# A hybrid decoder step on one core: reordering the first weight groups and the end of the kernel

### What is the reference?

```python
def _layer(h, s0, swa_fn, norm_g, w_in, w_gate_up, b_gate, gla_norm, w_out):
    u = _rmsnorm(h, norm_g)
    gla, g_gate, (sq, sk, sv), s_gate = _project(u, w_in, w_gate_up, b_gate)   # 1024 -> 2832 columns
    o_gla, S = _gla_branch(*gla, s0, gla_norm)      # S_t = diag(a_t) S_{t-1} + k_t v_t^T, o_t = q_t S_t
    o_swa, k_new, v_new = swa_fn(sq, sk, sv)        # softmax over 128 keys and one sink logit per head
    h = h + _merge(o_gla, g_gate, o_swa, s_gate, w_out)   # silu gates, then 1024 -> 1024
    return h, S, k_new, v_new

hp, S_p, k_p, v_p = _layer(hp, zeros, swa_prompt, ...)       # hp: (1, 2048, 1024)
hs, S_s, k_s, v_s = _layer(hs, state_gla, swa_sample, ...)   # hs: (8, 1, 1024), state (8, 4, 64, 128)
y_prompt, y_sample = _rmsnorm(hp, norm_f), _rmsnorm(hs, norm_f)
```

### What was edited?

- Head: the low split of the first weight groups, tile 1's norm and the keys and values of tile 0 get another order on VectorE; `proj(Tile(0), "sklow")` stands ahead of `gram(2)`; the sum for the gate weight's scale is taken with group 5 rather than the last, and the scale itself two groups earlier.
- End, sample: the state is loaded in the last iteration but one, into `xq` and `xT`. Its decay product, the spread-out keys (`s_km`) and the two query layouts are now GpSimd's; the PSUM copies of keys, values and low gate are ScalarE's. VectorE adds an outer product to the state in one instruction of 512 columns rather than four of 128. Scores for 8 tokens are one accumulated bank of 64 rows, with one softmax pass.
- End, order: the sample's outer products and scores stand ahead of the last tile's turn of its output rows, the state output (`s_gla_out`) ahead of the first output half, and `s_out_proj` between the two halves. The last tile's second half, norm and store are last.

```diff
-                  [("bc", "dve"), ("gqk", "act"), ("sq", "act"), ("sklow", "dve"), ("gv", "dve"), ("low", "act"),
-                   ("gates", "act"), ("z", "dve"), ("kt", "dve"), ("kv0", "dve"), ("kv1", "dve"), ("sc0", "dve"),
-                   ("sc1", "dve"), ("kv2", "dve"), ("kv3", "dve"), ("pT", "dve"), ("pv", "dve"), ("o", "dve"),
-                   ("ss", "dve"), ("y", "dve"), ("hs", "dve")],
+                  [("bc", "dve"), ("gqk", "act"), ("kt", "act"), ("sklow", "act"), ("gv", "act"), ("low", "act"),
+                   ("z", "dve"), ("gates", "act"), ("sq", "act"), ("kv0", "dve"), ("kv1", "dve"), ("sc", "act"),
+                   ("kv2", "dve"), ("kv3", "dve"), ("pT", "dve"), ("o", "dve"), ("pv", "dve"), ("ss", "dve"),
+                   ("y", "dve"), ("hs", "dve")],
...
-        s_state = wpart(NS * FT * DV).rearrange("p (b f c) -> p b f c", b=NS, f=FT)
+        s_states_at = [xq[:, :].rearrange("p (b f c) -> p b f c", b=NS // 2, f=FT),
+                       xT[:, :, :].rearrange("p d c -> p (d c)").rearrange("p (b f c) -> p b f c", b=NS // 2, f=FT)]
+        s_early = u_hi[:, 1].rearrange("p d c -> p (d c)").bitcast(F32)
+        s_kt = s_early[0:NS, 0:HG * DK]
+        s_z = s_early[:, 256:352].rearrange("p (s f b) -> p s f b", s=6, f=FT)
+        s_q2 = s_early[:, 352:384].rearrange("p (f b h) -> p f b h", f=FT, b=NS)
...
+            load_xq(Tile(1))
             load_w(2)
-            load_x(Tile(1))
+            load_xT(Tile(1))
             load_w(3)
...
+                if t.n == NT - 2:
+                    act_u.wait(sp, "ssq", t + 2)
+                    sp.dma_start(s_states_at[0], state_d[:, 0:NS // 2]).then_inc(state_in, 16)
+                    dve_u.wait(sp, "lo", t + 2)
+                    sp.dma_start(s_states_at[1], state_d[:, NS // 2:NS]).then_inc(state_in, 16)
...
+            after(sp, "dve_out")
+            sp.dma_start(ys_d, s_y).then_inc(tail_out, 16)
             dve_o.wait(sp, "y", t)
             sp.dma_start(y_d[bass.ds(t.n, 1)].rearrange("a p c -> (a p) c"), xres).then_inc(y_out, 16)
-            after(sp, "dve_out")
-            sp.dma_start(ys_d, s_y).then_inc(tail_out, 16)
...
-                if i == NG - 1:
+                if i == 5:
...
-            def s_scores(i):
-                bank = s_begin(f"sc{i}")
-                after(pe, "dve_qs")
-                for b in range(4):
-                    mm = nc.tensor.matmul(bank[0:8, b * P:b * P + P], s_qs[:, 4 * i + b, :], s_kT[:, 4 * i + b, :],
-                                          start=True, stop=True)
+            def s_scores():
+
+                bank = s_begin("sc")
+                pj.wait_freed(pe, "sq", S)
+                after(pe, "dve_kT")
+                for b in range(NS):
+                    mm = nc.tensor.matmul(bank[0:NS * 8, 0:P], s_qs[:, NS * 8 * b:NS * 8 * (b + 1)], s_kT[:, b, :],
+                                          start=b == 0, stop=b == NS - 1)
                 mm.then_inc(pj.full, 1)
...
             bound(0)
             gram(1)
             bound(1)
+            proj(Tile(0), "sklow")
+            bc(Tile(1))
             gram(2)
-            proj(Tile(0), "sklow")
             bound(2)
-            proj(Tile(0), "gqk", between={1: [(gram, 3)], 2: [(bc, Tile(1))]})
+            proj(Tile(0), "gqk", between={1: [(gram, 3)]})
             bound(3)
...
             proj(S, "gqk")
             scores(t, 0)
-            proj(S, "sq")
+            s_turn_keys()
             proj(S, "sklow")
+            proj(S, "gv", 4)
             turn_probs(t, 0)
             turn_probs(t, 1)
             scores(t, 1)
-            proj(S, "gv")
+            proj_rest(S, "gv", 4)
             s_turn_low()
             values(t, 0)
+            values(t, 1)
+            s_gate_up()
             proj(S, "gates")
-            values(t, 1)
+            leaf_scores(t)
             turn_probs(t, 2)
             turn_probs(t, 3)
-            s_gate_up()
-            leaf_scores(t)
+            proj(S, "sq")
+            level_scores(t, "L1", 0)
+            level_scores(t, "L2", 2)
             values(t, 2)
-            level_scores(t, "L1", 0)
             values(t, 3)
-            level_scores(t, "L2", 2)
-            s_turn_keys()
             turn_keys(t)
             gla_out(t)
             state_update(t)
             s_outer(0)
             s_outer(1)
+            s_scores()
+            s_outer(2)
+            s_outer(3)
             turn_out(t, 0)
             turn_out(t, 1)
-            s_scores(0)
-            s_scores(1)
-            out_proj(t, 0)
-            s_outer(2)
-            s_outer(3)
             s_turn_probs()
+            s_gla_out()
             s_values()
-            s_gla_out()
+            out_proj(t, 0, 0, 2)
             s_sum("ss", "dve_sq", s_on[:, 0, :])
-            out_proj(t, 1)
+            out_proj(t, 0, 2)
             s_out_proj()
+            out_proj(t, 1, 0, 5)
             s_sum("hs", "dve_hsum", s_hn[:, 0, :])
+            out_proj(t, 1, 5)
...
             take_qk(S)
+            s_take_kt()
             probs(t, 0)
             probs(t, 1)
-            take_sq(S)
+            s_take_kv()
             final_root(t + -1)
             probs_hi(t, 0)
             probs_hi(t, 1)
+            take_gv(S)
+            s_low()
             probs(t, 2)
             probs(t, 3)
-            s_low()
+            sink_term(t)
+            s_log_gate()
+            s_decay()
+            s_take_gates()
             probs_hi(t, 2)
             probs_hi(t, 3)
-            sink_term(t)
-            s_take_gates()
+            take_sq(S)
             take_kst(t)
-            s_log_gate()
             head_norm(t)
-            s_decay()
+            s_probs()
             take_out(t, 0)
             take_out(t, 1)
-            s_probs()
             s_rsqrt(s_on[:, 1, :], s_on[:, 2, :], s_on[:, 3, :], "ss", ["oln"])
+            s_rsqrt(s_hn[:, 1, :], s_hn[:, 2, :], s_hn[:, 3, :], "hs", ["hln"])
             final_square(t)
             final_root(t)
-            s_rsqrt(s_hn[:, 1, :], s_hn[:, 2, :], s_hn[:, 3, :], "hs", ["hln"])
...
-            def s_take_keys():
-
-                pj.wait_full(dve, "kt", S)
-                s_freed(V.tensor_copy(s_kt, pj.bank("kt", S)[0:NS, 0:HG * DK]))
-                pj.wait_freed(dve, "kt", S)
-                s_done(V.tensor_tensor(s_km, bcast(s_kt, 1, NS), bcast(ident[0:NS, 0:NS], 2, HG * DK), ALU.mult))
-
-            def s_queries():
-
-                s_done(V.memset(s_q2, 0.0))
-                after(dve, "dve_qz")
-                for h in range(2):
-                    r = h * DK
-                    q = V.tensor_copy(s_q2[r:r + DK, :, :, h], gq[r:r + DK, S.p, :, 0:NS])
-                s_done(q)
...
             def s_states(r):
 
-                if r == 0:
-                    dve.wait_ge(state_in, 16)
-                    after(dve, "act_a")
+                after(dve, "pool_sa")
                 pj.wait_full(dve, f"kv{r}", S)
-                for b in range(2):
-                    for f in range(FT):
-                        s = s_state[:, 2 * r + b, f, :]
-                        c = (2 * b + f) * DV
-                        up = V.scalar_tensor_tensor(out=s, in0=s, scalar=s_z[:, 4, f, 2 * r + b:2 * r + b + 1],
-                                                    in1=pj.bank(f"kv{r}", S)[:, c:c + DV], op0=ALU.mult, op1=ALU.add)
-                s_freed(up)
+                s = s_states_at[r // 2][:, 2 * (r % 2):2 * (r % 2) + 2].rearrange("p b f c -> p (b f c)")
+                s_freed(V.tensor_tensor(s, s, pj.bank(f"kv{r}", S)[:, :], ALU.add))
...
             split_u(Tile(0))
-            for i in range(NG):
+            lo_w(0, 0)
+            square_sum(1)
+            lo_w(0, 1)
+            mean_square(Tile(1))
+            scale_w(1)
+            norm_x(Tile(1))
+            lo_w(1, 0)
+            take_kv(Tile(0))
+            square_sum(2)
+            lo_w(1, 1)
+            scale_w(2)
+            scale_u(Tile(1))
+            lo_w(2, 0)
+            square_sum(3)
+            lo_w(2, 1)
+            scale_w(3)
+            split_u(Tile(1))
+            split_v(Tile(0))
+            for i in range(3, NG):
...
-                if i == NG - 2:
+                if i == 4:
...
             iterations(dve, body)
             t = Tile(NT - 1)
+            dve.wait_ge(s_sink_in, 16 * NS)
+            s_done(V.tensor_scalar(s_sink[:, 1:2], s_sink[:, 0:1], -1.0, None, ALU.mult))
             row_max(t, 0)
             row_max(t, 1)
+            final_mean(t + -1)
+            factors(t)
             take_pt(t, 0)
             take_pt(t, 1)
-            final_scale(t + -1)
-            take_kv(S)
-            V.tensor_scalar(vdiff[:, :], vf[:, t.p, :], inv[:, 2:3], 1.0 / V_UNIT, ALU.mult, ALU.mult
-                            ).then_inc(v_last, 1)
             row_max(t, 2)
             row_max(t, 3)
-            take_gv(S)
+            s_take_z()
+            final_scale(t + -1)
+            denominators(t)
```

(138 more changed lines are left out.)

78 lines of the change are left out of this document (33 added, 45 removed), and 2 rows, old and new, of the table smp.

### Where does the old version spend its time?

How to read it: one execution, slowest core, us unless ns; L and a number is a source line. 1 busy time by engine, 2 the same in 40 slices (tenths; PEclk the granted TensorE clock), 3 DMA queues, 4 the chain that set the end, 5 groups by cost and what they waited for, 6 DMA issues and landing times.

```text
span 924.0 us, 22438 instructions
## 1 busy us (share of the span) xinstructions
PE 890.3 (96%) x9073; PEld 625.4 (68%) x9073; DVE 696.8 (75%) x2252; ACT 382.0 (41%) x1001; POOL 64.9 (7%) x107
## 2 busy tenths in 40 slices
PE   8797999999999999999999999999999999999877
PEld 6786567585857676675858576766767585856755
DVE  5798686878777787868777777778686878777563
ACT  4455443535343343435353534435343535342311
POOL 0004010101000010101010100101010101000000
PEclk7898999999999999999999999999999999998776
DMA  9921002011020202020200102020202011010320
GB/s 373 365 92 70 1 1 93 1 45 49 6 87 2 92 1 93 2 93 1 82 12 24 70 2 92 2 92 2 93 1 93 1 41 53 7 45 18 113 114 25
DMA packets 15286, 56.55 MB, mean 61 GB/s; under 512 B 3601, under 2 KB 5065, under 8 KB 13904
## 3 DMA queue, kind: packets, MB, share of 16 engines
q1 hardware_dynamic: 14896, 55.05, 15.6%
q10 hardware_dynamic: 288, 0.07, 0.0%
HBM read 44.33 MB, written 10.78 MB: 60 GB/s over the span
## 4 chain that ended last, share of the span: by engine, by line
PE 91%; DVE 6%; issue 1%; DMA 1%; POOL 1%; ACT 0%; SPq 0%; DVEq 0%; ACTq 0%
PE bank L553 25%; PE bank L554 24%; PE bank L555 24%; PE bank L746 3%; PE bank L660 2%; PE bank L607 2%; PE bank L793 2%; PE bank L672 2%; PE bank L766 1%; PE bank L770 1%; PE bank L732 1%; PE bank L781 1%; DMA w_out_hi<-in_w 1%; PE bank L879 1%; POOL w_gate_up_hi_hi_lo L2045 1%
## 5 line engine op out<-in xcount | busy, mean ns | idle before, releaser
L553 PE MATMUL bank<-u_hi,w_in_hi_lo 128*128 128x128 f16 (+1 forms) x1288 | 212.1, 216 | 6.7 <-DVE w_in_hi_lo L1688 5.1
L554 PE MATMUL bank<-u_lo,w_in_hi_lo 128*128 128x128 f16 (+1 forms) x1288 | 211.7, 216 | 0.0
L555 PE MATMUL bank<-u_hi,w_in_hi_lo 128*128 128x128 f16 (+1 forms) x1288 | 211.6, 216 | 0.0
L554 PE MATMUL bank<-w_in_hi_lo,u_hi 128*128 128x512 f16 (+3 forms) x528 | 175.8, 341 | 0.0
L555 PE MATMUL bank<-w_in_hi_lo,u_lo 128*128 128x512 f16 (+3 forms) x528 | 175.8, 341 | 0.0
L553 PE MATMUL bank<-w_in_hi_lo,u_hi 128*128 128x512 f16 (+3 forms) x528 | 175.5, 342 | 0.0
L553 PEld LDWEIGHTS bank<-u_hi,w_in_hi_lo 128*128 128x128 f16 x1288 | 125.4, 100 | 19.7 <-issue 13.2
L554 PEld LDWEIGHTS bank<-u_lo,w_in_hi_lo 128*128 128x128 f16 x1288 | 125.2, 100 | 0.2
L555 PEld LDWEIGHTS bank<-u_hi,w_in_hi_lo 128*128 128x128 f16 x1288 | 125.2, 99 | 0.0
L553 PE MATMUL bank<-w_out_hi,ogT_hi 128*128 128x512 f16 x256 | 97.8, 382 | 0.0
L554 PE MATMUL bank<-w_out_lo,ogT_hi 128*128 128x512 f16 x256 | 97.8, 382 | 0.0
(11 more groups left out here) (293 smaller groups left out, 1749.5 us busy)
## 6 DMA issues: line engine op xcount, KB each, us to landing
xT<-in_xT SPq DMA_DIRECT2D x16, 512.0 KB, 4.8
x_rows<-in_xq SPq DMA_DIRECT2D x16, 512.0 KB
flex<-in_w SPq DMA_DIRECT2D x4, 2048.0 KB, 10.9
flex<-in_xq SPq DMA_DIRECT2D x16, 512.0 KB, 3.9
out_y<-flex SPq DMA_DIRECT2D x16, 512.0 KB, 2.6
w_out_lo<-in_w SPq DMA_DIRECT2D x2, 2048.0 KB, 11.0
w_out_hi<-in_w SPq DMA_DIRECT2D x1, 2048.0 KB, 9.4
w_out_hi<-in_w SPq DMA_DIRECT2D x1, 1088.0 KB, 7.2
```

Source lines behind the costliest of these rows:

```text
L553: nc.tensor.matmul(out, a_hi, b_hi, start=start and i == 0, stop=False)
L554: nc.tensor.matmul(out, a_hi, b_lo, start=False, stop=False)
L555: mm = nc.tensor.matmul(out, a_lo, b_hi, start=False, stop=stop and i == last)
```

### How fast was the old version?

| what | value |
|---|---|
| the time, median of 3 runs | 923.99 us |
| the profiled execution, its own time | 925.82 us |
| its span | 924.0 us |
| TensorE (PE) busy | 890.3 us, 96% |
| VectorE (DVE) busy | 696.8 us, 75% |
| ScalarE (ACT) busy | 382.0 us, 41% |
| GpSimd (POOL) busy | 64.9 us, 7% |
| chain that ended last, share of TensorE | 91% |
| chain, share of VectorE | 6% |

### Did it help?

Run time stayed within half a per cent, down by 0.46%.

The changed kernel takes 920.83 us, the median of 6 runs (920.1 to 921.99), beside 924.17 us for the kernel before (6 runs, 923.54 to 926.31). The ratio is 0.9954, with a 95% interval from 0.9932 to 0.9976: faster by 0.46%, or 3.3 us between the medians. The forecast was 914 us.

The account below looks back on a forecast made before the run. TensorE was taken as the bound through the iterations, with gains only where it waits in head and end: 923.99 - 4.5 (head) - 5 (filled wait) - 2 (softmax, norm) + 1.5 (closing) = 914 us, 8 chances in 10 for 906.5 to 919.5 us.

Parts of the forecast that it names:

- The head: First 110 us: earlier first-group split and gate weight's scale save half of TensorE's 5.1 and 4.8 us waits, 4.5 us.
- The end: After the iterations: about 5 us and 2 us of waits saved, against about 1.5 us more from ending with the prompt.
- The saved waits: End: scores and two outer products fill about 5 us of the 5.57 us wait; softmax and norm give about 2 us.
- Ending with the prompt: Kernel's close: prompt's norm and 512 KB store, 2.6 us to landing, replace the sample's short chain, about 1.5 us more.
- the sum's assumption that it stays the same: End: the sum has terms for waits and the closing chain, none for a change in TensorE's own busy time.
- outer products near 877 us: End: GpSimd's decay takes about 4 us and the keys another 4, so the outer products start near 877 us.
- GpSimd's serial chain: End: decay then spread keys finish late, turn 8 us late, about 927 us; slower by over 0.2% given 0.05.
- comes hardly earlier: End, last turn of the output rows: hardly earlier, since outer products start near 877 us; no size given.

### Why was the prediction wrong: the head held, the end did not?

What was measured is a gain of 3.3 us (924.17 to 920.83 us), and its main cause is the head, the new order in which the first weight groups are split and the gate weight's scale is taken. With the head's part alone the kernel was faster by 0.53% (0.35 to 0.72%), with the end's part alone by 0.07% (between 0.21% faster and 0.08% slower). The prediction was 914 us, 10 us faster, with 4.5 us from the head and 5.5 us from the end.

- **The head, forecast at 4.5 us, about half of the 9.9 us that TensorE waited there for VectorE and GpSimd: right.** Alone it brought 4.9 us (0.53% of 925.36 us). GpSimd's step on the gates of the last tile but one, a mark just ahead of the end, came 4.05 us earlier in the traces of before and after. The reason given, that VectorE has the same work and only half comes through, held as well: with the gate weight's scale alone moved ahead the 4.8 us wait went, a 3.1 us wait for VectorE appeared, and 1.6 us were left. The larger part, 3.6 us, came from the new order of the low splits, tile 1's norm and the first keys. That it would be half and not a third or two thirds was a guess, worked out from nothing, and its closeness is partly luck.
- **The end, forecast at 5.5 us: this is the step that failed.** It was the sum of 7 us that shorter waits of TensorE should save (5 us of scores and outer products filling the 5.57 us wait ahead of the turned rows, 2 us in the softmax and the norm) and 1.5 us that ending with the prompt's norm and store should cost. Alone, the end was worth 0.6 us. Both terms were mis-sized: the first came to 3.5 to 3.9 us, the second to 3.6 to 4.4 us.
- **The saved waits, 7 us forecast.** The 5.57 us wait went, but new waits of 1.13 us (until VectorE has added an outer product to the state), 1.00 us (until ScalarE has read the scores) and 2.05 us (the softmax, which VectorE does behind the copies of the turned rows) took part of its place. TensorE's waits ahead of its last output product fell from 9.5 to 5.6 us, 3.9 us. The runs agree: with the head alone the kernel took 920.72 us, and with the head and the whole end but for its closing order 917.22 us, 3.5 us less (3.8 us by the ratios).
- **Ending with the prompt, 1.5 us forecast.** With the closing order alone turned back (the prompt's second half, norm and store first, the sample's output product, norm and store last) the changed kernel took 917.22 us, 0.94% faster than before rather than 0.46%. So this order costs 3.6 us between the medians, 4.4 us by the ratios, each of which is known to about 2 us. In the traces it is 1.9 us of closing chain (7.6 us behind the last output product rather than 5.7 us), 2.2 us of TensorE's busy time at a lower granted clock (19.22 us at 0.76 rather than 17.00 us at 0.90) and 0.5 us of idle. The prediction counted the chain alone and took a product's duration as fixed.
- **TensorE's own time against the kernel before.** Over the whole end the sum's assumption that it stays the same held in the traces: 70.6 us busy before, 70.4 us after. The last wide half took 7.5 us behind the sample's narrow products instead of 5.2 us at 0.216 us a product, but the one of before took 7.05 us behind the state output, and earlier work of the end ran at a higher level than before. What the closing order did was to throw away TensorE time that the rest of the end had won.
- **GpSimd.** The prediction put the outer products near 877 us, behind 4 us of decay and 4 us of spread keys. Each had that length (3.8 and 3.76 us), but the state was already loaded and the decay ready to start at 854 us, so the keys were done at 862.85 us and the outer products started at 866.9 us, waiting for nobody. GpSimd's serial chain, named as the way to a slower kernel, did not happen.
- **The turn of the output rows "comes hardly earlier": right.** Counted from the sample's first projection it started at 43.0 us before and 41.8 us after, 1.2 us earlier, since VectorE's own steps (two state additions among them) lie ahead of it. The reason given, outer products near 877 us, was not the one: they ran 10 us sooner.

Inside the 3.5 to 3.9 us that the rest of the end is worth, which of its parts (work moved to GpSimd and ScalarE, one softmax pass, wider additions, earlier state load) carries how much was not taken apart. That the end alone measures next to nothing, and not a loss, rests on an interval 2.6 us wide.

The place of the state output, ahead of the first output half, was neither gain nor loss as far as the runs can tell: with it behind that half the kernel took 920.86 us. The products of the state output ran in 3.8 us instead of 7.0 us there. Against that stood waits of 1.5 and 2.2 us for the other engines and nine more wide products at the lower level.

The Trainium skill, page "TensorE: Matmul & The Clock Gate", section "What's actually happening", knows two levels of the clock, 1.2 and 2.4 GHz. The traces agree: wide products stand 0.43 us apart where the granted clock is 0.50, and 0.216 us apart where it is 1.00.

### What carries over to other kernels?

Let the chain behind the bound engine's last long stretch be the shortest one that there is: a small output's norm and 5.7 us of tail belong there, and the large output's norm and store beside other work. Put wide products directly behind wide ones and the sample's 192 output products of 8 columns last: these lose almost nothing at the lower level (26.8 ns each against 25.1 ns), and a wide half behind them took 7.5 us rather than 5.2 us. Being narrow is not enough for that: the 32 f32 products of 2 columns took 7.0 us at the lower level and 3.8 us near the full one. And a wait filled in one place is worth only what does not come back as a wait on the engine next in line: count the waits of the whole stretch (9.5 to 5.6 us here) and not the one that vanished (5.57 us).

### What I had not expected of the hardware

- TensorE busy without a pause can run at the lower level. In the changed kernel the 32 products of the state output, with 2 columns each, are busy for 7.00 of 7.00 us at a granted clock of 0.50. They start behind a wait of 2.05 us at a level that had already fallen, and with the 16 products of the values behind them TensorE is busy for 10.2 us on end without the level rising; it rose after the first six wide products that followed. The same 32 products directly behind a wide half take 3.8 us at 0.95. What the engine did before, not only whether it was busy, went with the level.
- The three small steps on 16x256 with which GpSimd starts the gate weight's split took 4.93 us before, 6.74 us in the changed kernel and 11.06 us with the early scale alone. Beside them VectorE ran one, two and four of its low splits of 2.34 us each, so every further split went with about 2 us more on GpSimd:

```profile
71.08 4.93 POOL L2045 TENSOR_SCALAR w_gate_up_hi_hi_lo<-w_gate_up,gate_scale 16x256 f16<-16x256 f32 x3 [70.65 <-DVE gate_scale L1901]
```

```profile
53.96 6.74 POOL L2050 TENSOR_SCALAR w_gate_up_hi_hi_lo<-w_gate_up,gate_scale 16x256 f16<-16x256 f32 x3 [53.53 <-DVE gate_scale L1906]
```

```profile
59.22 11.06 POOL L2045 TENSOR_SCALAR w_gate_up_hi_hi_lo<-w_gate_up,gate_scale 16x256 f16<-16x256 f32 x3 [58.79 <-DVE gate_scale L1901]
```

The Trainium skill, page "SBUF — State Buffer", section "Who interferes with whom", says that VectorE and GpSimd share one pair of ports as an exclusive lock, so that a GpSimd instruction that reads SBUF contends with a VectorE instruction that has two SBUF inputs. The lengthened steps agree with that, since a low split reads the weights and their high part. No run here takes VectorE's work away beside them, so the cause is argued and not shown.
